# Expert loop in pairs: a 96-slot item and a 64-slot item in turn, experts placed by sorted token count

## What was changed

An iteration of the loop now takes two items: one of 96 slots and one of 64. There are four main iterations. Experts are ranked by token count, with expert 0 put first whatever its count; ranks 0 to 3 go to the 96-slot places in turn, ranks 4 to 7 to the 64-slot places. Tokens beyond a place's slots go to a 96-slot place of an extra iteration, one for each overflow; the 64-slot place of an extra iteration matches no token, and its weights are loaded all the same. The counters of the semaphores go by iterations of two items. The first selection and gather no longer depend on the table of items, which is computed behind them; the table is now made on VectorE alone, without the two TensorE products of before.

```diff
-NITEM = 16
+NIT = 10
+NPOS = 2 * NIT
 CAP = 96
+SCAP = 64
 NG = CAP // 32
+GROUPS = (NG, SCAP // 32)
+NMAIN = NE // 2
...
-            def gather():
-                for g in range(NG):
+            def gather(ng):
+                for g in range(ng):
...
-            def scatter():
+            def scatter(ng):
...
-                i = nc.snap(item_reg, min_val=0, max_val=NITEM - 1)
+                i = nc.snap(item_reg, min_val=0, max_val=NIT - 1)
+                for s, ng in enumerate(GROUPS):
+                    ahead = GROUPS[1 - s]
...
+                    def project(full, n0, width, b0, free, between=None):
                         for q in range(4):
                             w = c3(slot(n0 + q), 2, 4 * width)
-                            for g in range(NG):
+                            for g in range(ng):
...
+                    def down(half, n0, q):
...
+                        for g in range(ng):
...
             expert(0, first_free)
             sp.wait_ge(S["tab_ready"], 2)
-            rest = sp.value_load(tab[0:1, NITEM + 1:NITEM + 2], min_val=1, max_val=NITEM - 1)
+            rest = sp.value_load(tab[0:1, NPOS + 1:NPOS + 2], min_val=1, max_val=NPOS - 1)
             with sp.Fori(0, rest) as i:
                 e = sp.value_load(tab[0:1, bass.ds(i + 1, 1)], min_val=0, max_val=NE - 1)
...
+                step(nc.gpsimd.memset(kj[:, :], -1.0))
+                step(nc.gpsimd.memset(jb[:, 2 * NMAIN:], 1000.0))
+                for k in range(NIT - NMAIN):
+                    j = 2 * (NMAIN + k)
+                    step(nc.gpsimd.memset(kj[:, j:j + 1], float(k)))
+                    step(nc.gpsimd.memset(jb[:, j:j + 1], float(CAP * k)))
+                step(nc.gpsimd.memset(keyb[:, 0:1], 1e6))
+                for e in range(1, NE):
+                    step(nc.gpsimd.memset(keyb[:, e:e + 1], float(-e)))
...
+            step(V.scalar_tensor_tensor(out=ekey[:, :], in0=b[:, 2 * NE:3 * NE], scalar=8.0, in1=keyb[:, :],
+                                        op0=ALU.mult, op1=ALU.add))
+            step(tt_(beats[:, :, :], ekey[:, :].unsqueeze(1).broadcast_to([P, NE, NE]),
+                     ekey[:, :].unsqueeze(2).broadcast_to([P, NE, NE]), ALU.is_gt))
...
+            pick(lambda t: pos[:, t, 0:1], NG).then_inc(S["sel_item"], 1)
+            step(V.tensor_reduce(out=rank[:, :], in_=beats[:, :, :], op=ALU.add, axis=AX))
+            step(V.tensor_scalar(over[:, :], tot[:, :], float(CAP), None, ALU.subtract))
+            step(V.tensor_scalar(small[:, :], rank[:, :], NMAIN - 0.5, None, ALU.is_gt))
+            step(V.tensor_scalar(place2[:, :], rank[:, :], 2.0, None, ALU.mult))
+            step(V.scalar_tensor_tensor(out=place2[:, :], in0=small[:, :], scalar=1.0 - 2 * NMAIN, in1=place2[:, :],
+                                        op0=ALU.mult, op1=ALU.add))
+            step(V.scalar_tensor_tensor(out=over[:, :], in0=small[:, :], scalar=float(CAP - SCAP), in1=over[:, :],
+                                        op0=ALU.mult, op1=ALU.add))
+            step(V.tensor_scalar(extra[:, :], over[:, :], 0.5, None, ALU.is_gt))
+            step(V.scalar_tensor_tensor(out=extra[:, :], in0=over[:, :], scalar=CAP + 0.5, in1=extra[:, :],
+                                        op0=ALU.is_gt, op1=ALU.add))
+            step(V.tensor_tensor_scan(cb[:, :], extra[:, :], extra[:, :], 0.0, ALU.add, ALU.max))
...
+            step(V.tensor_scalar(count[:, 0:1], cb[0:1, NE - 1:NE], float(NMAIN), None, ALU.add))
+            step(V.tensor_scalar(count[:, 1:2], cb[0:1, NE - 1:NE], 2.0, 2.0 * NMAIN - 1.0, ALU.mult, ALU.add))
```

More of the change, by code:

```diff
@@ L59 @@
 CAP = 96
+SCAP = 64
 NG = CAP // 32
+GROUPS = (NG, SCAP // 32)
+NSLOT = sum(GROUPS)
+NMAIN = NE // 2
 HALVES = ((0, 512), (2048, 384))
@@ L112, in trunk @@
         iota = place("iota", [P, P])
-        tab = place("tab", [1, 2 * NITEM], dt=I32)
+        tab = place("tab", [1, NPOS + 2], dt=I32)
+        kj = place("kj", [P, NPOS])
+        jb = place("jb", [P, NPOS])
+        keyb = place("keyb", [P, NE])
         pidx = place("pidx", [P, 1])
@@ L222, in trunk @@
                                 ("gt", [P, NT, NE]), ("ex", [P, NT, NE]), ("pos", [P, NT, NE]),
[L223 to L230, removed]
+                                ("tot", [P, NE]), ("ekey", [P, NE]), ("rank", [P, NE]),
+                                ("small", [P, NE]), ("place2", [P, NE]), ("over", [P, NE]), ("extra", [P, NE]),
+                                ("cb", [P, NE]), ("first", [P, NE]), ("capx", [P, NE]), ("count", [1, 2]),
+                                ("eid", [P, NPOS]), ("base", [P, NPOS]),
+                                ("posI", [P, NT, NPOS]), ("gateI", [P, NT, NPOS])])
+        (ht, xg, Ys, SpT, Sl, Sp, lg, mr, sl, eqr, csr, nr, gt, ex, pos) = (E[n] for n in (
+            "ht", "xg", "Ys", "SpT", "Sl", "Sp", "lg", "mr", "sl", "eqr", "csr", "nr", "gt", "ex", "pos"))
+        H = overlay(h0 + D * 4, sq0, [("beats", [P, NE, NE]), ("oh", [P, NPOS, NE]), ("ohx", [P, NPOS, NE]),
+                                      ("ohf", [P, NPOS, NE]), ("pr", [P, NT, NPOS, NE])])
+        beats, oh, ohx, ohf, pr = (H[n] for n in ("beats", "oh", "ohx", "ohf", "pr"))
+        (tot, ekey, rank, small, place2, over, extra, cb, first, capx, count) = (E[n] for n in (
+            "tot", "ekey", "rank", "small", "place2", "over", "extra", "cb", "first", "capx", "count"))
+        eid, base, posI, gateI = (E[n] for n in ("eid", "base", "posI", "gateI"))
         F = overlay(lora0, lora1, [("gs", [P, NG, 512]), ("av", [P, NG, 512])])
@@ L1078, in project @@
-                def project(full, n0, width, b0, free, between=None):
-                    for q in range(4):
[L1080 to L1140, removed]
@@ L1141, in _, with slot, scatter_add, gate_bank @@
-                pe.wait_ge(S["sel_item"], i + 2)
-                gather()
+                i = nc.snap(item_reg, min_val=0, max_val=NIT - 1)
+                for s, ng in enumerate(GROUPS):
+                    ahead = GROUPS[1 - s]
+                    done_half = (2 * NG * s, 2 * NG * s + ng)
+                    def slot(n):
+                        n += NLOAD * s
+                        si, r = ring_at(n), n // NSE
+                        pe.wait_ge(slot_full[si], i * 96 + 16 * (loads[si] + r + 1))
+                        return slots[si]
+                    def scatter_add():
+                        if s:
+                            pe.wait_ge(S["spt_done"], i * 3 + 3)
+                            pe.wait_ge(S["ys_act"], i * 2 + 2)
+                            pe.wait_ge(S["ys_dve"], i + 1)
+                        else:
+                            pe.wait_ge(S["spt_done"], i * 3 + 1)
+                            pe.wait_ge(S["ys_act"], i * 2 + 1)
+                        scatter(ahead)
+                    def project(full, n0, width, b0, free, between=None):
+                        for q in range(4):
+                            if q == 2 and between is not None:
+                                between()
+                            w = c3(slot(n0 + q), 2, 4 * width)
+                            for g in range(ng):
+                                if q == 0 and free is not None:
+                                    free(g)
+                                for kk in range(2):
+                                    k = 2 * q + kk
+                                    for p in range(4):
+                                        o = banks[b0 + g][32 * p:32 * p + 32, 0:width]
+                                        ins = mm(o.rearrange("s (b c) -> s b c", c=32), xg[:, g, k, :],
+                                                 strip(w[:, kk, :], p), start=k == 0, stop=k == KD - 1)
+                                if q == 3 and g < ng - 1:
+                                    ins.then_inc(S[full], 1)
+                            ins.then_inc(S["slots_used"], 1)
+                    def down(half, n0, q):
+                        nb_ = HALVES[half][1] // P
+                        w = c3(slot(n0 + q), nb_, D)
+                        for g in range(ng):
+                            if q == 0:
+                                pe.wait_ge(S["aT_done"], i * 10 + (done_half[half] + g + 1))
+                                if half == 0 and g == 2:
+                                    pe.wait_ge(S["x_done"], i * 8 + 4)
+                            o = banks[7][:, 0:256] if g == 2 else banks[6][:, 256 * g:256 * g + 256]
+                            for b in range(nb_):
+                                for p in range(4):
+                                    ins = mm(o[32 * p:32 * p + 32, :], aT[:, g, nb_ * q + b, :],
+                                             w[:, b, 256 * p:256 * p + 256],
+                                             start=half == 0 and q == 0 and b == 0 and g != 1,
+                                             stop=half == 1 and q == 3 and b == nb_ - 1, skip_group_check=True)
```

(192 more changed lines are left out.)

78 lines of the change are left out of this document (9 added, 69 removed).

## The program it belongs to

```python
def moe_ffn(h, router_w, router_b, w_gate, w_up, w_down):
    logits = (h @ router_w).astype(jnp.float32) + router_b.astype(jnp.float32)
    top_v, top_i = lax.top_k(logits, 2)
    top_p = jax.nn.softmax(top_v, axis=-1)
    gates = jnp.sum(jax.nn.one_hot(top_i, 8, dtype=jnp.float32) * top_p[..., None], axis=-2)
    y = jnp.zeros_like(h)
    for e in range(8):          # w_gate[e], w_up[e]: 1024 x 3584; w_down[e]: 3584 x 1024
        y = y + gates[..., e:e + 1] * swiglu(h, w_gate[e], w_up[e], w_down[e])
    return y
```

## Where the time went without the edit

| | before |
|---|---|
| time, median of 3 runs | 1827.63 us (1826.28 to 1828.94) |
| span of the profiled execution | 1823.8 us |
| TensorE busy | 1783.8 us (98%) |
| VectorE busy | 382.6 us (21%) |
| ScalarE busy | 235.5 us (13%) |
| read from HBM | 458.92 MB, 252 GB/s over the span |
| highest of the 40 slices | 416 GB/s |

### Profiler output for the unedited kernel

One profiled execution on the slowest core, in us unless ns is written; L12 is line 12 of the kernel. 1 busy time (PEld: TensorE's weight loads), 2 busy tenths in 40 slices (PEclk: granted clock), 3 DMA queues, 4 the chain that ended last, 5 costly groups with the idle time before them and its releaser, 6 DMA issues.

```text
span 1823.8 us, 42826 instructions
## 1 busy us (share of the span) xinstructions
PE 1783.8 (98%) x19767; PEld 1144.0 (63%) x19767; DVE 382.6 (21%) x813; ACT 235.5 (13%) x478; POOL 49.7 (3%) x106
## 2 busy tenths in 40 slices
PE   8999999999999999999799999999999999999998
PEld 6888878888888888878435344353443534435344
DVE  1556142000001557142300102001020010110101
ACT  2324120000002325120100000000000000000001
POOL 3000100000000000100000000000000000000000
PEclk9999999899999999999899999999999999999999
DMA  8332224334434342226699999999999999999991
GB/s 242 116 139 102 87 94 168 110 138 166 156 111 135 116 139 93 96 94 276 227 371 382 376 373 416 379 383 382 371 416 370 385 379 384 409 374 374 384 380 56
DMA packets 123336, 462.67 MB, mean 254 GB/s; under 512 B 9932, under 2 KB 20862, under 8 KB 106782
## 3 DMA queue, kind: packets, MB, share of 16 engines
q1 hardware_dynamic: 123166, 459.99, 66.7%
HBM read 458.92 MB, written 1.05 MB: 252 GB/s over the span
## 4 chain that ended last, share of the span: by engine, by line
PE 97%; DVE 1%; ACT 0%; issue 0%; DMA 0%; DVEq 0%; ACTq 0%
PE bank L1090 32%; PE bank L411 25%; PE bank L1107 16%; PE bank L989 4%; PE bank L935 3%; PE bank L771 2%; PE bank L891 2%; PE bank L1044 1%; PE bank L978 1%; PE bank L1054 1%; PE bank L724 1%; PE bank L452 1%; PE bank L405 1%; PE bank L814 0%; PE bank L693 0%
## 5 line engine op out<-in xcount | busy, mean ns | idle before, releaser
L1090 PE MATMUL bank<-slot,xg 128*32 128x512 f32 (+1 forms) x6144 | 581.9, 539 | 0.0
L411 PE MATMUL bank<-h,slot 128*128 128x256 f32 x2080 | 461.9, 381 | 0.0
L1090 PEld LDWEIGHTS bank<-slot,xg 128*32 128x32 f32 x6144 | 198.8, 110 | 372.4 <-issue 369.2
L411 PEld LDWEIGHTS bank<-h,slot 128*128 128x128 f32 x2080 | 392.2, 190 | 58.4 <-issue 6.7
L1107 PE MATMUL bank<-slot,aT 128*32 128x256 f32 x5376 | 293.0, 379 | 0.0
L1107 PEld LDWEIGHTS bank<-slot,aT 128*32 128x32 f32 x5376 | 174.9, 110 | 118.6 <-issue 6.2
L2306 DVE TENSOR_TENSOR av<-gs,bank 128x512 f32<-128x512 f32 (+1 forms) x48 | 29.8, 621 | 577.0 <-PE bank L1090 575.0
L989 PE MATMUL bank<-hid,slot 128*128 128x256 f32 x352 | 77.0, 380 | 0.9 <-DVE hid L2165 0.9
L989 PEld LDWEIGHTS bank<-hid,slot 128*128 128x128 f32 x352 | 66.9, 190 | 10.2 <-issue 1.2
L1735 ACT ACTIVATE gs<-bank 128x512 f32<-128x512 f32 (+1 forms) x48 | 25.2, 543 | 284.6 <-PE bank L1090 284.5
L1740 ACT ACTIVATE SpT<-bank 128x512 f32<-128x512 f32 x8 | 4.8, 597 | 413.8 <-PE bank L1137 413.8
(11 more groups left out here) (425 smaller groups left out, 1098.2 us busy)
## 6 DMA issues: line engine op xcount, KB each, us to landing
slot<-in_moe_w_gate SPq DMA_DIRECT2D x32, 2048.0 KB, 12.5
slot<-in_moe_w_up SPq DMA_DIRECT2D x32, 2048.0 KB, 17.3
slot<-in_moe_w_down SPq DMA_DIRECT2D x32, 2048.0 KB, 10.9
slot<-in_moe_w_gate SPq DMA_DIRECT2D x32, 1536.0 KB, 8.6
slot<-in_moe_w_up SPq DMA_DIRECT2D x32, 1536.0 KB, 11.4
slot<-in_moe_w_down SPq DMA_DIRECT2D x32, 1536.0 KB, 8.8
slot<-in_w_in SPq DMA_DIRECT2D x18, 2048.0 KB, 8.0
slot<-in_ffn_w_gate SPq DMA_DIRECT2D x5, 2048.0 KB, 7.8
```

What stands on the lines that cost most here:

```text
L411: ins = mm(o, w[:, k, c:c + n], rhs[:, k, :], start=k == 0, stop=k == nk - 1)
L1090: ins = mm(o.rearrange("s (b c) -> s b c", c=32), xg[:, g, k, :], strip(w[:, kk, :], p), start=k == 0, stop=k == KD - 1)
```

## On the chip

The edit saved 5.1% of the run time.

| | before | after |
|---|---|---|
| time, median | 1828.29 us (1826.28 to 1830.58, 4 runs) | 1735.51 us (1733.47 to 1737.37, 4 runs) |
| ratio of times, 95% interval | | 0.9491 (0.9477 to 0.9504) |
| span of the profiled execution | 1823.8 us | 1735.6 us |
| TensorE busy | 1783.8 us (98%) | 1646.6 us (95%) |
| read from HBM | 458.92 MB | 458.92 MB |

The change made the kernel faster by about 93 us. The spans are of one execution each, which is why they differ by 88 us and not 93. The bytes read are the same as before, so there were eight items and no extra iteration.

A forecast was written before the change was run, and what follows sets the result against it. It took TensorE to set the pace before and DMA at 392 GB/s after: 300 MB from 1000 us in 765 us, plus tail 25 and 4 us, less up to 5 for the gather, about 1789; taken as 1785 us, range 1745 to 2015.

The forecast's parts named there:

- TensorE sets the pace before, the loads after: Expert loop: TensorE, busy without a gap, sets the pace; after the change a pair is bound by DMA at 225 us.
- 146 us out of the three groups: TensorE's main groups in the expert loop: a third cut from four items, about 36 us each, 146 us in all.
- 392 GB/s as the limit of the loads: Expert loop: DMA share of 0.98 to 1.00 at 377 to 392 GB/s; a 44 MB item needs about 112 us.
- 416 GB/s, the best of the page's slices: Expert weight loads: at this faster rate the time would be about 1745 us, the lower end of the range.
- the forecast's own sum: From 1000 us: 765 us of loads at 392 GB/s, tail of 25 us, 4 us to time, gather gain; about 1789 us.
- 300 MB left at 1000 us: Expert weights: of 352 MB, 16 MB lie in the ring at 890 us and 37 MB follow by 1000 us.
- the tail behind them: After the last weights land: some 25 us instead of 39, since TensorE no longer trails by a ring of slots.
- from span to time: End of the sum: 4 us added to get from the span to the measured time.
- The other side: an overflow: A 64-slot expert with over 64 tokens costs an extra iteration, 88 MB, about 225 us, 2010 us for one; chance about 0.4.
- Gather without the item table: Before the loop: the first gather no longer waits for the item table, giving back up to 5 us of 10.
- Granted clock: In TensorE's new waits: a lower granted clock would take only part of the gain; no size given.

## Looking back

### Why the prediction was right in direction and wrong in size

**Main cause of the outcome.** The change took 132 us out of the busy time of TensorE's three main groups (gate, up and down products) in the expert loop (876 to 744 us) and some 7 us out of gather and scatter (49.7 to 42.7). Of that it gave back 53.6 us as waits for weights, because the bytes stayed and the loads became what sets the time. That leaves about 86 us of the 88 us by which the span fell (1823.8 to 1735.6). The limit of the loads decides how much of the cut is kept, and it is 423 GB/s in the kernel after. With fewer bytes of the down weights loaded and TensorE's work unchanged, the changed kernel took 1665.6 us in one run, its three groups took 732 us, and TensorE waited for no load: what the loads withhold is about 70 us, some 5 of them an earlier start of the loop in that execution. With all bytes loaded and half of its up products left out instead, some 123 us of work, it took 1725.0 us, only 10.5 less.

**Step that held: TensorE sets the pace before, the loads after.** Before, TensorE had no gap in the loop; after, it waits 53.6 us for loads, and the chain that ends last leads back to a load that lands at 1711.0 us. The forecast took 146 us out of the three groups. In the run with fewer bytes they took 732 us, 144 less than before, which bears it out; in the changed kernel 12 of these came back inside products that ran while loads were late.

**Step that failed: 392 GB/s as the limit of the loads.** The forecast read a DMA share of 0.98 to 1.00 as a sign that the engines could give no more than they gave, 377 to 392 GB/s, and named 416 GB/s, the best of the page's slices, only as an outer case. But that rate was a mean over bursts. Stretches of 10 us of the kernel before (us, busy time of TensorE, its weight loads, VectorE, ScalarE and GpSimd, granted clock, DMA share, GB/s) show it:

```profile
1100.00:1110.00 10.00, 10.00 (x188) 5.99 (x184) 1.36 (x3) 0.00 (x0) 0.00 (x0) 1.00 1.02 424
1140.00:1150.00 10.00, 10.00 (x96) 2.99 (x92) 0.00 (x0) 2.56 (x4) 0.00 (x0) 1.00 0.94 337
1020.00:1030.00 10.00, 10.00 (x100) 3.02 (x96) 1.59 (x5) 2.96 (x4) 0.00 (x0) 1.00 0.94 364
1080.00:1090.00 10.00, 10.00 (x160) 4.95 (x153) 0.00 (x0) 0.00 (x0) 0.00 (x0) 1.00 0.89 313
1040.00:1050.00 10.00, 10.00 (x104) 3.12 (x96) 4.00 (x6) 0.00 (x0) 0.00 (x0) 1.00 1.00 353
```

In the first stretch the share is 1.02 and the rate 424; in the fourth the rate is 313, a quarter less, but the share still 0.89. A share of 0.94 can hide a rate of 337, and one of 1.00 a rate of 353. The dips go with a lack of issued loads: counted in pieces of 5 us from 1000 to 1500 us of the kernel before, the 47 pieces with 2.5 or more loads issued and not yet landed ran at 418 GB/s on average, the 31 with fewer than 2 at 343. So about 418 GB/s was there to be read before the change. The times to land said it too: the median 2 MB gate load landed 12.5 us after its issue before, and 22.6 us in the kernel after, where loads really queue.

With 423 instead of 392 GB/s the forecast's own sum comes out: 300 MB left at 1000 us take 709 us instead of 765, 56 us less than the 1789 it had, so 1733 us against 1735.5 measured. That it fits so closely is in part luck, since small errors cancel: the last weights landed at 1714.6 us and not at 1709; the tail behind them was 21.0 us and not 25, and from span to time it was 1.8 us and not 4. And 423 could not be read before the change. With the ring of slots where it lay before, the rate that lasts is 413 to 414 GB/s; with 414 the sum gives 1749 us, and the changed kernel with its ring moved back to that position took 1750.7.

The Trainium skill states the limit: its page "HBM Reference", section "Specifications (TRN2)", says that a core streaming alone reaches well above the per-core share, about 425 GB/s, bounded by its 16 DMA engines. This case's traces agree, with 421 to 424 GB/s over most stretches of the loop after the change; with the ring 64 bytes further on it was 414.

**What no step named: where the ring starts.** The new tables moved the ring of slots from an address 64 bytes past a multiple of 256 onto a multiple. The forecast had no term for it. With the ring of the changed kernel moved back to 64 past, and nothing changed but the tiles behind it moving along, the loads fell to 414 GB/s and the kernel took 1750.7 us instead of 1735.5. With the kernel before, half of its up products left out so that loads set its time, a move of the ring onto a multiple of 256 raised the loads from 413 to 421 GB/s and cut 1756.5 us to 1739.1. So about 15 of the 93 us gained are an accident of the layout; the change proper, with the ring as far past a multiple of 256 as before, is worth about 77 us (1827.5 to 1750.7). The miss of 49.5 us against the forecast splits accordingly: 34 from 392 read instead of 414, 15 from the layout. At 1750.7 us the time would have lain inside the forecast's range.

The Trainium skill, page "DMA: Bandwidth & Descriptors", section "How a descriptor splits into AXI transactions", says, by the vendor's account, of a read that it is cut at 256-byte boundaries, and that one which starts off a boundary costs extra. What the runs here show is on the other side, the address that a load writes to, and agrees in direction (2% at 64 bytes off, some 4 to 5 ns for each packet of 4 to 8 KB); which mechanism it is they don't show.

**The other side: an overflow.** The forecast gave it a chance of 0.4 and a price of 225 us. It did not occur: the draw has 81, 61, 61, 50, 63, 89, 60 and 47 tokens for experts 0 to 7, and the four 64-slot places took 61, 60, 50 and 47, so that the fullest had three slots to spare. With the experts placed by index instead of by count, expert 5 with its 89 tokens overflowed, and the kernel took 1947.5 us, 212 us for one extra iteration. The mechanism was right and its price 6% high, by the same wrong rate; that the draw left no overflow was not known to the forecast.

**Gather without the item table.** The forecast counted up to 5 us. The stretch from the router's normalising step to the loop's first expert product shrank from 18.4 to 11.1 us (871.2 to 889.6 us before, 875.2 to 886.4 after), 7.3 us; but the work ahead of it ended 4 us later in the profiled execution, so the loop began only 3.2 us earlier. The changed kernel with fewer bytes loaded began it at 881.5 us, so this varies by some 5 us between executions.

**Granted clock.** The forecast feared that new waits could lower it. In the kernel after it stayed at 1.00 in the stretches of 100 us but one (0.98), with waits of at most 2.2 us.

### What to carry to other kernels

Before taking a rate as the limit of the loads, cut the busy stretch into pieces far shorter than one round of the loop: the limit is the rate of the pieces in which loads are queued, not the mean of a stretch in which another engine sets the pace. A share near 1 does not tell the two apart; the number of loads issued and not yet landed does. A cut of compute then keeps only what lies above bytes over that rate. Then print where large load targets start when small tables are added in front of them, since a shift of 64 bytes was worth 15 us here.

### What was not expected of the hardware

- The rate of HBM loads depended on the start of their SBUF target: 421 to 423 GB/s over 500 us with the ring on a multiple of 256 bytes, 413 to 414 with it 64 bytes past one, in two pairs of kernels, at the same DMA share of 1.02. Each packet took some 4 to 5 ns longer, whether of 4, 6 or 8 KB (159.6 against 163.7 ns for those of 4 KB).
- The DMA share does not fall in step with the rate in stretches of 10 us: 1.02 at 424 GB/s, 1.00 at 353, 0.89 at 313.
- In the kernel before with half of its up products left out, TensorE paused up to 3.9 us at the start of each further iteration, 25.9 us over seven, for nothing that the profile names (24.9 us with the ring moved as well). With all products no such pauses are listed, before or after the change; the changed kernel with half of its up products left out has three, 6.1 us in all. In each of the seven, one packet of 16 KB on the queue that the profile calls "instruction" starts 0.7 to 1.1 us into the pause, and the products resume 2.75 to 2.82 us behind its start. In the kernel before with all products a packet starts 2.85 to 3.45 us ahead of the same product, and TensorE does not pause. That points to a wait for instructions; no run tried it, so the cause stays open. The chain (start us, us, what) at one of the pauses:

```profile
1089.74 2.77 PE bank L1044 x48
1092.51 0.02 issue
1092.53 0.46 DVE xg L2324
1092.99 3.28 issue
1096.28 12.06 PE bank L1090 x96
```
